# Decoder step: the MLP's way back for six groups in seven block products, with DRAM block sums for both weight matrices

**Profiler page.** How to read it: one execution, slowest core, us unless ns; L and a number is a source line. 1 busy time by engine, 2 the same in 40 slices (tenths; PEclk the granted TensorE clock), 3 DMA queues, 4 the chain that set the end, 5 groups by cost and what they waited for, 6 DMA issues and landing times. The chain is left out here.

```text
span 678.8 us, 14055 instructions
## 1 busy us (share of the span) xinstructions
PE 667.7 (98%) x5515; PEld 642.8 (95%) x5515; DVE 406.4 (60%) x778; ACT 328.7 (48%) x666; POOL 304.7 (45%) x374
## 2 busy tenths in 40 slices
PE   8999999999999999999989999999999999999996
PEld 5999999999998689999989999999999999999995
DVE  7756656486663645769885653745545537455346
ACT  6766666777655424546363523425325234253122
POOL 4556244454364224325793533534434334243317
PEclk9999999999999999999989999999999999999999
DMA  6457553564739924422739976848755335242003
GB/s 228 153 182 233 147 156 90 129 169 135 202 101 357 352 72 147 153 63 96 203 91 310 248 202 186 230 144 210 226 165 167 105 125 157 92 155 64 1 1 132
DMA packets 57431, 108.28 MB, mean 160 GB/s; under 512 B 6164, under 2 KB 21556, under 8 KB 56598
## 3 DMA queue, kind: packets, MB, share of 16 engines
q1 hardware_dynamic: 46022, 90.90, 39.9%
q0 software_dynamic: 4480, 12.59, 10.9%
q10 hardware_dynamic: 6864, 3.90, 1.9%
HBM read 101.76 MB, written 30.77 MB: 195 GB/s over the span
## 5 line engine op out<-in xcount | busy, mean ns | idle before, releaser
L806 POOL TENSOR_TENSOR w_lo<-w_raw,w_hi 128x256 fp32r<-128x256 f32 x144 | 123.0, 894 | 146.7 <-ACT w_hi L935 146.6
L2014 PE MATMUL acc<-h_hi,w_hi 128*128 128x288 f32 (+1 forms) x416 | 128.8, 310 | 1.1 <-DVE h_lo L1411 0.4
L2014 PE MATMUL acc<-h_lo,w_hi 128*128 128x288 f32 (+1 forms) x416 | 119.6, 288 | 0.0
L2014 PE MATMUL acc<-h_hi,w_lo 128*128 128x288 f32 (+1 forms) x416 | 119.6, 287 | 0.0
L1951 DVE TENSOR_TENSOR res<-res,acc 128x256 f32<-128x256 f32 x96 | 37.7, 434 | 76.0 <-PE acc L2413 76.0
L2014 PEld LDWEIGHTS acc<-h_hi,w_hi 128*128 128x128 f32 x416 | 78.6, 189 | 3.3 <-DVE h_lo L1411 1.8
L2413 PE MATMUL acc<-m_hi,w_lo 128*128 128x256 f32 (+1 forms) x384 | 79.2, 287 | 0.0
L2413 PE MATMUL acc<-m_hi,w_hi 128*128 128x256 f32 (+1 forms) x384 | 79.1, 287 | 0.0
L2413 PE MATMUL acc<-m_lo,w_hi 128*128 128x256 f32 (+1 forms) x384 | 79.1, 287 | 0.0
L2014 PEld LDWEIGHTS acc<-h_lo,w_hi 128*128 128x128 f32 x416 | 78.6, 189 | 0.3
L2014 PEld LDWEIGHTS acc<-h_hi,w_lo 128*128 128x128 f32 x416 | 78.2, 188 | 0.0
(11 more groups left out here) (425 smaller groups left out, 1928.4 us busy)
## 6 DMA issues: line engine op xcount, KB each, us to landing
w_raw<-weights SPq DMA_DIRECT2D x42, 512.0 KB, 3.5
block_sums<-weights SPq DMA_DIRECT2D x24, 512.0 KB, 5.2
raw_a<-weights SPq DMA_DIRECT2D x28, 256.0 KB, 4.6
block_sums<-weights POOLq DMA_DIRECT2D x12, 512.0 KB, 7.5
block_sums<-block_sums POOLq DMA_DIRECT2D x12, 512.0 KB, 6.6
raw_b<-weights SPq DMA_DIRECT2D x24, 256.0 KB, 4.9
raw_c<-weights SPq DMA_DIRECT2D x22, 256.0 KB, 3.3
w_raw<-weights SPq DMA_DIRECT2D x18, 256.0 KB, 3.2
```

The costliest lines, as they stand in the source:

```text
L806: op = pool.tensor_tensor(w_lo[:, slot, part], w_raw[:, stage, part], w_hi[:, slot, part].bitcast(F32), ALU.subtract)
L2014: mm = pe.matmul(out, w[:, slot, cols(k)], x[:, ks[k], halves(hf)], start=(fresh and k == 0 and pas == 0), stop=last)
```

**Old kernel.**

- Time, median of 3 runs: 679.13 us (676.64 to 680.79)
- The profiled execution, its time: 680.66 us
- The profiled execution, its span: 678.8 us
- TensorE busy, share of the span: 667.7 us, 98%
- VectorE busy: 406.4 us, 60%
- ScalarE busy: 328.7 us, 48%
- GpSimd busy: 304.7 us, 45%
- DMA, moved over the span: 108.28 MB, mean 160 GB/s
- Mean granted TensorE clock: 0.995 of full speed

**Task.**

```python
D_MODEL = 1024
D_FF = 4 * D_MODEL

h = layer_norm(DEEPNORM_ALPHA * h + mixed @ w_out, ln1_g, ln1_b)
f = jnp.square(jax.nn.relu(h @ w_ff1)) @ w_ff2
h = layer_norm(DEEPNORM_ALPHA * h + f, ln2_g, ln2_b)
```

**Patch.** The down products of groups 1 to 6 are taken in pairs of groups, in six items of seven block products each: a block product runs over two groups and two output tiles, for half the tokens. The sums of `w_ff2` blocks that they need are formed in DRAM as well, so there are 48 sums for 24: 31 of them are issued beside the weight units before the rounds (14 before) and 17 in the rounds, one for every seven parts. The sums and differences of hidden tiles are formed by VectorE and split into high and low parts. Formed parts have eight places for eleven. VectorE forms six of the seven low parts of an up item and six of the fourteen of a down item (four of seven, and four of eight, before), GpSimd the others. The last group goes down plainly, as before.

```diff
@@ -57,10 +57,9 @@
 ROUNDS = NG - STRASSEN
 PRODUCTS = 7
 PART = KT * P // 2
-PARTS = 2 * PRODUCTS + 2 * FG
-W_AT = (8, 9, 10, 4, 5, 6, 7, 0, 1, 2, 3)
+RING_PARTS, RAW_PARTS = 2 * RING, 12
+W_AT = (4, 5, 6, 7, 0, 1, 2, 3)
 EVEN = T // 2
-UP_BANKS = 6
 K_RING = 8
 K_EARLY = 2
 K_SLOT = (*range(8), 2, 3, 4, 5, 6, 7)
...
+        ORDER = [("up", 2, 0), ("up", 2, 1), ("down", 1, 0), ("up", 3, 0), ("down", 1, 1), ("up", 3, 1),
+                 ("up", 4, 0), ("up", 4, 1), ("down", 3, 0), ("up", 5, 0), ("down", 3, 1), ("up", 5, 1),
+                 ("up", 6, 0), ("up", 6, 1), ("down", 5, 0), ("up", 7, 0), ("up", 7, 1), ("down", 5, 1),
+                 ("last", 7, 0)]
+        LAST = len(ORDER) - 1
+        DOWN_ORDER = ((0, 3, 1, 2, 4, 5, 6), tuple(range(PRODUCTS)))
+        DOWN_PARTS = (((0, 0), (3, 0), (1, 0), (0, 1), (3, 1), (1, 1)) + tuple((x, g) for x in (2, 4, 5, 6) for g in (0, 1)),
+                      tuple((x, g) for x in range(PRODUCTS) for g in (0, 1)))
...
         def part_at(i):
+            r = W_AT[i % RING_PARTS]
+            cols = slice(PART * (r % 2), PART * (r % 2 + 1))
+            return w_hi[:, r // 2, cols], w_lo[:, r // 2, cols]
         def part_free(i):
+            return USED[i - RING_PARTS] if i >= RING_PARTS else HALF0 - 2 * DOWNS + 4 * (i // 2 + 1)
...
+        def first_unit(kind, g):
+            return FF0 + 3 * FG + (2 * FG * (g - 2) if kind == "up" else 2 * FG * (g - 1) + (FG if g < NG - 1 else 0))
+        def block_source(i):
             first, second = slice(0, PART), slice(PART, 2 * PART)
-            if is_up(it) and x in SUMS:
-                return block_sums[it // 3, SUMS.index(x), :, it % 3, :]
-            if is_up(it):
-                u = FF0 + 3 * FG + 2 * FG * (it // 3) + 2 * (it % 3)
-                j, half = {0: (0, first), 3: (0, second), 6: (1, second)}[x]
-            else:
-                u = FF0 + 3 * FG + 2 * FG * (it // 3) + (FG if it < ITEMS_FF - 1 else 0)
-                j, half = x // 2, (first, second)[x % 2]
-            return weights[u + j][:, half]
+            it, x = PART_LIST[i]
+            kind, g, j = ORDER[it]
+            if kind == "last":
+                return weights[first_unit("down", g) + x // 2][:, (first, second)[x % 2]]
+            if kind == "down":
+                x, g = x[0], g + x[1]
+            if x in SUMS:
+                return block_sums[SUM_GROUPS.index((kind, g)), SUMS.index(x), :, j, :]
+            row, half = {0: (0, first), 3: (0, second), 6: (1, second)}[x]
+            return weights[first_unit(kind, g) + j + 2 * row][:, half]
...
-        SUM_UNITS = (5, 7, 9, 11, 13, 15, 17, 19, 21, 23, 31, 33, 35, 37)
-        SUM_ITEMS = range(2, 2 + 4 * ROUNDS - len(SUM_UNITS))
+        ALL_SUMS = 4 * len(SUM_GROUPS)
+        SUM_UNITS = (*range(4, 23), 25, 28, *range(30, 40))
+        SUM_STEP = PRODUCTS
...
         def by_dve(i):
-            return item_of(i)[1] % 2 == 0
+            it, x = PART_LIST[i]
+            if ORDER[it][0] == "down":
+                return x[1] == 1 and x[0] < 6
+            return x != 5
...
+        def down_bank(it, x, m):
+            second = (s_bank[0], s_bank[1]) if up_index(it) % 2 == 0 else (o_bank, acc[:, 2])
+            return ((acc[:, 0], acc[:, 1]), second, (t_bank, acc[:, 3]))[(0, 1, 0, 2, 0, 1, 0)[x]][m][:, 0:EVEN]
+        def inner(x, g, p):
+            tile = FG * (1 - g) + p
+            if x in (0, 5):
+                side = LEFT if x == 0 else RIGHT
+                return m_hi[:, tile, side], m_lo[:, tile, side]
+            if x in (3, 1):
+                side = LEFT if x == 3 else RIGHT
+                return m_hi[:, tile + 2, side], m_lo[:, tile + 2, side]
+            y = {4: 0, 2: 1, 6: 2}[x]
+            return n_hi[:, y, 2 * g + p, :], n_lo[:, y, 2 * g + p, :]
...
+            def load_block(i):
+                if i >= RAW_PARTS:
+                    sp.wait_ge(*lo_count(i - RAW_PARTS))
+                if sums_needed(i):
+                    sp.wait_ge(sum_added, 16 * sums_needed(i))
+                sp.dma_start(block_at(i), block_source(i)).then_inc(block_sem(i)[0], 16)
...
+                for i in range(4, ALL_PARTS):
+                    if i in (8, 10):
+                        sp.wait_ge(lo_done, FF0 + 3 * FG + (i - 10) // 2)
+                    n, ahead = divmod(i - 8, SUM_STEP)
+                    if ahead == 0 and 0 <= n < ALL_SUMS - len(SUM_UNITS):
+                        copy_sum(len(SUM_UNITS) + n)
+                    load_block(i)
...
+                    n, ahead = divmod(i - 6, SUM_STEP)
+                    if ahead == 0 and 0 <= n < ALL_SUMS - len(SUM_UNITS):
+                        add_sum(len(SUM_UNITS) + n)
             mlp(pool, segment, rounds)
...
+            def pair_high(v, step):
+                g, p, b = 1 - (v // 2) % 2, v % 2, pair_tiles(v)
+                tile = FG * g + p
+                if v >= SUMMED_PAIRS:
+                    act.wait_ge(hid_squared, pair_squared(v))
+                    act.activation(h_hi[:, p:p + 3:2, :], b, ACT.Copy).then_inc(hid_hi_done, 1)
+                elif step == 0:
+                    act.wait_ge(hid_squared, pair_squared(v))
+                    act.activation(m_hi[:, tile:tile + 3:2, LEFT], b[:, :, LEFT], ACT.Copy).then_inc(hid_hi_done, 1)
+                elif step == 1:
+                    act.wait_ge(t_summed, 4 + 3 * v + 1)
+                    act.activation(m_hi[:, tile + 2, RIGHT], t_sum0[:, 0, :], ACT.Copy).then_inc(hid_hi_done, 1)
+                elif step == 2:
+                    act.activation(m_hi[:, tile, RIGHT], b[:, 1, RIGHT], ACT.Copy, scale=-1.0).then_inc(hid_hi_done, 1)
+                else:
+                    act.wait_ge(t_summed, 4 + 3 * v + 3)
+                    act.activation(n_hi[:, :, 2 * (1 - g) + p, :], t_sum0[:, 1:4, :], ACT.Copy).then_inc(hid_hi_done, 1)
...
+            def pair_sum(v, step):
+                b = pair_tiles(v)
+                if step == 0:
+                    dve.wait_ge(hid_squared, pair_squared(v))
+                    dve.wait_ge(hid_lo_done, parts_of(v))
+                    dve.tensor_tensor(t_sum0[:, 0:2, :], b[:, :, RIGHT], b[:, 0, :].rearrange("p (s c) -> p s c", s=2),
+                                      ALU.subtract).then_inc(t_summed, 1)
+                else:
+                    dve.wait_ge(t_summed, 4 + 3 * v + step)
+                if step == 1:
+                    dve.tensor_tensor(t_sum0[:, 2, :], t_sum0[:, 0, :], b[:, 1, RIGHT], ALU.subtract).then_inc(t_summed, 1)
+                if step == 2:
+                    dve.scalar_tensor_tensor(t_sum0[:, 3, :], t_sum0[:, 2, :], -1.0, b[:, 1, LEFT], ALU.mult,
+                                             ALU.subtract).then_inc(t_summed, 1)
+            def pair_low(v, step):
+                g, p, b = 1 - (v // 2) % 2, v % 2, pair_tiles(v)
+                tile = FG * g + p
+                dve.wait_ge(hid_hi_done, parts_of(v) + step + 1)
+                if v >= SUMMED_PAIRS:
+                    op = dve.tensor_tensor(h_lo[:, p:p + 3:2, :], b, h_hi[:, p:p + 3:2, :].bitcast(F32), ALU.subtract)
+                elif step == 0:
+                    op = dve.tensor_tensor(m_lo[:, tile:tile + 3:2, LEFT], b[:, :, LEFT],
+                                           m_hi[:, tile:tile + 3:2, LEFT].bitcast(F32), ALU.subtract)
+                elif step == 1:
+                    op = dve.tensor_tensor(m_lo[:, tile + 2, RIGHT], t_sum0[:, 0, :],
+                                           m_hi[:, tile + 2, RIGHT].bitcast(F32), ALU.subtract)
+                elif step == 2:
+                    op = dve.scalar_tensor_tensor(m_lo[:, tile, RIGHT], b[:, 1, RIGHT], -1.0,
+                                                  m_hi[:, tile, RIGHT].bitcast(F32), ALU.mult, ALU.subtract)
+                else:
+                    k = 2 * (1 - g) + p
+                    op = dve.tensor_tensor(n_lo[:, :, k, :], t_sum0[:, 1:4, :], n_hi[:, :, k, :].bitcast(F32),
+                                           ALU.subtract)
+                op.then_inc(hid_lo_done, 1)
+            def add_down(it, x, m):
+                kind, g, j = ORDER[it]
+                at = used(it, (x, 1)) - 1 + m
+                row, side = {0: (0, LEFT), 3: (0, LEFT), 1: (1, RIGHT), 4: (1, RIGHT), 2: (0, RIGHT), 5: (0, RIGHT),
+                             6: (1, LEFT)}[x]
+                tile = res[:, 2 * j + 4 * row + m, side]
+                dve.wait_ge(half_done, at)
+                if x in (3, 4, 5):
+                    dve.wait_ge(acc_dve, down_read(it, {3: 0, 4: 1, 5: 2}[x], m))
+                dve.tensor_tensor(tile, tile, down_bank(it, x, m),
+                                  ALU.add if x < 4 else ALU.subtract).then_inc(acc_dve, 1)
+                        for y, (x, g2) in enumerate(DOWN_PARTS[j]):
+                            if g2:
+                                for m in range(2):
+                                    add_down(it, x, m)
+                            rest_to(i + y + 5)
```

(195 more changed lines are left out.)

329 lines of the change are left out of this document (119 added, 210 removed).

**Effect.** Change in run time: +1.7%.

The changed kernel takes 689.07 us (median of 4 runs, 688.23 to 693.0) beside 678.36 us before: the ratio is 1.0167, with a 95% interval of 1.0116 to 1.0218. It is slower by 11 us where 12 us less were forecast. The profiled execution has a span of 687.2 us (before: 678.8 us).

A forecast was written before the change was run, and what follows sets the result against it. The prediction took TensorE to bound the kernel where the change acts: 679.1 us, less 17.9 us of matmuls, plus 6 us of waits, made 667 us, with a range of 658 to 683 us.

The forecast's parts named there:

- That 144 matmuls less take 17.9 us off TensorE: Way back of groups 1 to 6: matmuls fall from 1152 to 1008, at 124.6 ns each, saving 17.9 us.
- That TensorE would go on setting the pace: In the rounds: TensorE, busy for the whole 40 us of the stretches looked at, bounds the kernel where the change acts.
- That some 6 us of waits would be lost in the rounds and ahead of them: Rounds, and thicker sums before them: waits of some microseconds only, adding about 6 us.
- That VectorE had room, at 88% of two groups' time: In one period of two groups: VectorE has some 73 us of work in 83.7 us of TensorE, 88%.
- That the transfers came closer still, with 1.44 us of DMA in each 1.50 us: First 17 x 7 parts of the rounds: transfers take 1.44 us in each 1.50 us a part lasts.
- That the strongest case against was 688 us: Over 178 us: transfers and VectorE late, parts 15% late, 27 us lost, 688 us; chance of any slower result 0.15.
- What the sums cost ahead of the rounds: Before the rounds: the thicker sums were counted within the about 6 us of waits, with no separate figure.

**Why the prediction was wrong.**

The main cause: TensorE does 144 matmuls less, but in the rounds it waits for VectorE, which GpSimd holds up, and ahead of the rounds it waits for what the additional sums in DRAM delay: weights that come late, and VectorE. With GpSimd's low parts in the rounds cut to an eighth, and nothing else touched, the rounds fall from 268.9 to 257.1 us; with all sums left out, they start 13.2 us earlier; with both, the kernel takes 663.9 us for 689.07.

**That 144 matmuls less take 17.9 us off TensorE** was right as an amount: at the old pace the rounds would take 252.5 us for 270.5. That TensorE would go on setting the pace was not. With GpSimd's low parts cut short, and VectorE free, the rounds come to 257.0 us. The 4.5 us above 252.5 were not pursued; what is left of the list of waits in the rounds is mostly 0.6 us at a time for VectorE's sums into the outputs.

**That some 6 us of waits would be lost in the rounds and ahead of them** is the step that failed: it was 26 us (17.9 us expected less, 8.4 us more in the profiled spans), 16.4 in the rounds, 9.7 ahead of them, 0.3 behind.

**That VectorE had room, at 88% of two groups' time.** Its amount was about right: 73 us foretold, 71 us measured in one such period, which took 90 us instead of 84. Wrong was to take the mean over the period as room. Three up items follow one another there, then a way back, each with the hidden tiles of the one before; in 48 us around this VectorE was busy for 43.7, and the chain of waits ran through VectorE almost without a break. And the durations in the sum already held GpSimd's interference at the old rate. Of VectorE's subtracts of 512 columns from 300 us on, those with GpSimd idle took 682 ns before and 683 ns after; those with a GpSimd subtract running for over half of their time, and no add issued by GpSimd meanwhile, took 1027 and 1043 ns, but there were 39 of them for 19. Over the rounds VectorE's instructions took 38 us longer than the quickest quarter of their own form, for 15 us before. The sum had no term for it.

The Trainium skill, page "SBUF — State Buffer", section "Who interferes with whom", says that a VectorE instruction with two SBUF inputs contends with a GpSimd instruction that reads SBUF, and that one with at most one SBUF input, outside its two-port modes, does not. The traces agree: 683 against 1043 ns for the subtract of two SBUF tiles, while before the change VectorE's sums of 272 columns from PSUM took 439 ns with GpSimd busy and with it idle.

**That the transfers came closer still, with 1.44 us of DMA in each 1.50 us**, was right as a load and wrong as a limit. The DMA share reached 0.97 over 20 us in which TensorE issued its full 161 matmuls; with the sums left out it fell from 0.77 to 0.51 over the rounds, and these took 268.2 us for 268.9.

**That the strongest case against was 688 us**, by transfers and VectorE running 15% late through the rounds. The time came out so, but by chance: the rounds lost 16.4 us and not 27, by VectorE and not by the transfers, and over a third of the loss lay ahead of the rounds, which that case left out.

**What the sums cost ahead of the rounds** was put at a part of the 6 us. Without any sums the rounds began 13.2 us earlier, and the kernel before, with 14 of them there and another order of work in the head, began its rounds 3.5 us later than the one with none. Of the 13.2 us, 4.5 were lost before TensorE reached the head, the last stage before the rounds. Some 2.5 of these were lost by 75 us, where the chain of waits goes through a load of weights that landed 11.6 us after its issue. The other 8.7 us were lost in the head.

The changed kernel's trace shows two things around the head: seven VectorE instructions between 317 and 362 us that took 2.8 to 3.7 us too long, each right behind an add issued by GpSimd (one before the change, none without sums); and 6.8 us of TensorE at half clock after the longest wait began (3.4 us before, none in the head without sums). The holding is not needed for a long head, though. In three kernels that differ from the changed one only in how low parts for the rounds are formed, two instructions were held in that stretch, and the head still took 54.9, 56.0 and 58.5 us (57.7 in the changed kernel, 49.0 without sums). The chain of waits ran there through the copies and adds themselves, 5 to 9 us each, which GpSimd waits for one after another before it forms the low part of the next weight unit. In the changed kernel VectorE was busy for 55.8 of the head's 57.7 us and the chain ran through it, so there the holding had filled the same time. No run took away one of the two and left the other as it was: with the adds replaced by plain copies on the queue of the weights no instruction was held so, and the rounds began at 379.4 us all the same, as weights came late behind those copies; that kernel moved more bytes than the changed one.

The new split of the low parts (VectorE 6 of 7 and 6 of 14) is a share of the loss in the rounds: with the old one they took 262.9 us, 6.0 us less, and the kernel 685.87 us.

**What to carry to other kernels.**

Before work is moved to an engine because its mean share leaves room, add it up over the densest stretch of the order of work, and take each duration from instructions that ran undisturbed and from disturbed ones apart. Two engines that both subtract SBUF tiles were not two engines' worth here: the kernel got 11.8 us back when work was taken from GpSimd alone, though TensorE waited for VectorE. Look, too, at what stands in line behind a wait for a transfer: here the low parts of weights stood behind the adds of the sums. The saving on TensorE was worth no more than what fed it could keep up with.

**What the hardware showed that was not expected.**

- Seven VectorE instructions were held not for one GpSimd instruction but for a run of them. Each started while GpSimd was issuing an add to DRAM, and GpSimd then ran the four subtracts of a weight unit's low part in a row: 3.79 us for a square that takes 0.72 us, and 3.61 us for a sum of 272 columns that takes 0.44. Without an add before the run the two engines took turns, as in the kernel with no sums, where GpSimd's subtracts went on beside subtracts of 1088 columns that took 1.83 us (1.28 us undisturbed). The Trainium skill, page "SBUF — State Buffer", section "SBUF: two separate sides", says that whichever of the two engines starts first gets the shared ports for its whole instruction, and that the other is blocked until then; the holds measured here lasted for four of GpSimd's.
- Fewer low parts on VectorE and more on GpSimd made VectorE's other instructions quicker, too: with the old split the time over the quickest quarter of each form was 29 us for 38 in the rounds, though GpSimd was busy for 150 us of the rounds for 133.
- TensorE's clock fell ahead of the rounds: during a wait of 4.0 us in the head it went down to 1.2 GHz for 6.8 us. In the 5 us from 355 us, 3.7 of them at 1.2 GHz, 24 matmuls were issued; without sums, at 2.4 GHz throughout, 42.
